# Moving two of eight weighted row sums at the end of a mixture-of-experts trunk from VectorE to GpSimd

**Trace summary.** One profiled execution on the slowest core, in us unless ns is written; L12 is line 12 of the kernel. 1 busy time (PEld: TensorE's weight loads), 2 busy tenths in 40 slices (PEclk: granted clock), 3 DMA queues, 4 the chain that ended last, 5 costly groups with the idle time before them and its releaser, 6 DMA issues.

```text
span 906.6 us, 15450 instructions
## 1 busy us (share of the span) xinstructions
PE 829.3 (91%) x5319; PEld 573.5 (63%) x5320; DVE 331.0 (37%) x608; ACT 200.2 (22%) x295; POOL 153.5 (17%) x241
## 2 busy tenths in 40 slices
PE   7999999999999999998998999999999999878850
PEld 6888878888888888895554555455545555434420
DVE  3799996841555246257111101111011111010107
ACT  4633435141542224141000000000000000000003
POOL 4231801000230000010311122112211122211100
PEclk9999999999999999999999999999999999999985
DMA  8693321833234938558999999999999999999966
GB/s 263 130 195 97 115 71 21 173 94 97 90 94 146 418 130 309 226 207 330 399 417 422 419 421 422 424 423 425 423 422 425 421 422 426 422 423 426 420 249 241
DMA packets 71744, 265.19 MB, mean 292 GB/s; under 512 B 29526, under 2 KB 30550, under 8 KB 54516
## 3 DMA queue, kind: packets, MB, share of 16 engines
q1 hardware_dynamic: 65428, 254.10, 73.9%
q0 software_dynamic: 6128, 10.45, 3.1%
q10 hardware_dynamic: 144, 0.02, 0.0%
HBM read 256.59 MB, written 16.52 MB: 301 GB/s over the span
## 4 chain that ended last, share of the span: by engine, by line
PE 75%; SPq 10%; DMA 6%; DVE 5%; issue 2%; ACT 1%; POOL 0%; DVEq 0%; POOLq 0%; ACTq 0%
PE ps L1070 35%; PE ps L465 19%; PE ps L481 10%; SPq L448 7%; DMA slot_x<-in_exp_w_gate 5%; PE ps L1055 2%; SPq L446 2%; PE ps L1047 1%; PE ps L471 1%; DVE pair L709 1%; DVE pair L704 1%; DMA ssm<-choice_rows 1%; DVE hl L754 1%; PE ps L1215 1%; PE ps L591 1%
## 5 line engine op out<-in xcount | busy, mean ns | idle before, releaser
L704 DVE TENSOR_TENSOR pair<-pair,ps 128x256 f32<-128x256 f32 x32 | 13.5, 421 | 338.7 <-PE ps L465 338.7
L1070 PE MATMUL ps<-h_hi,w_hi 128*128 128x512 f32 x280 | 109.2, 390 | 0.0
L1070 PE MATMUL ps<-h_hi,w_lo 128*128 128x512 f32 x280 | 109.0, 389 | 0.0
L1070 PE MATMUL ps<-h_lo,w_hi 128*128 128x512 f32 x280 | 108.9, 389 | 0.0
L1497 DVE TENSOR_TENSOR w_lo<-raw,w_hi 128x1024 fp32r<-128x1024 f32 x56 | 71.7, 1283 | 99.7 <-ACT w_hi L1301 99.0
L1301 ACT CAST w_hi<-raw 128x1024 fp32r<-128x1024 f32 x59 | 61.8, 1050 | 189.4 <-PE ps L1070 189.4
L465 PE MATMUL ps<-ssm,pair 128*64 128x256 f32 x832 | 94.5, 384 | 4.9 <-DMA ssm<-in_exp_w_gate 4.1
L465 PEld LDWEIGHTS ps<-ssm,pair 128*64 128x64 f32 x832 | 61.0, 139 | 42.5 <-issue 15.1
L768 ACT COPY late<-ps 128x512 f32<-128x512 f32 x35 | 20.5, 586 | 300.2 <-PE ps L481 300.2
L852 POOL DMA_INDIRECT choice_rows<-late,put_now x35 | 35.6, 1017 | 295.4 <-ACT late L768 245.8
L1070 PEld LDWEIGHTS ps<-h_hi,w_lo 128*128 128x128 f32 x280 | 52.5, 188 | 11.0
(11 more groups left out here) (334 smaller groups left out, 1217.2 us busy)
## 6 DMA issues: line engine op xcount, KB each, us to landing
ssm<-in_exp_w_gate SPq DMA_DIRECT2D x16, 2048.0 KB, 25.9
raw<-in_w_in SPq DMA_DIRECT2D x40, 512.0 KB, 4.0
au<-in_exp_w_up SPq DMA_DIRECT2D x8, 2048.0 KB, 28.7
ssm<-in_exp_w_up SPq DMA_DIRECT2D x8, 2048.0 KB, 24.9
ssm<-in_exp_w_down SPq DMA_DIRECT2D x8, 2048.0 KB, 25.2
hl<-in_exp_w_down SPq DMA_DIRECT2D x8, 2048.0 KB, 28.6
slot_x<-in_exp_w_gate SPq DMA_DIRECT2D x8, 2048.0 KB, 32.1
raw<-in_exp_w_down SPq DMA_DIRECT2D x8, 2048.0 KB, 31.2
```

Source lines behind the costliest of these rows:

```text
L704: nc.vector.tensor_tensor(act_cols, silu_cols, up_now, ALU.mult).then_inc(act_ready, 1)
L1070: t = nc.tensor.matmul(bank, lhs, rhs, start=k == 0 and n == 0, stop=k == 2 * count - 1 and n == 2)
```

**Timings so far.**

| what | value |
|---|---|
| median of 3 runs | 907.28 us (905.81 to 907.66) |
| profiled execution | 908.32 us, span 906.6 us |
| TensorE matmul busy | 829.3 us (91%) |
| VectorE busy | 331.0 us (37%) |
| ScalarE busy | 200.2 us (22%) |
| GpSimd busy | 153.5 us (17%) |

**Computes.**

```python
g_val, g_idx = lax.top_k(g_probs, 1)                  # one group of 4
e_val, e_idx = lax.top_k(e_sel, EXPERT_TOP_K)         # two experts inside it
e_w = jax.nn.softmax(e_val, axis=-1) * g_val
...
for e in range(N_EXPERTS):
    y = (jax.nn.silu(t @ w_gate[e]) * (t @ w_up[e])) @ w_down[e]
    out = out + combine[:, e:e + 1] * y
...
x = x + hier_moe(h2, ...)
return rmsnorm(x, norm_final_g)    # y = x * rsqrt(mean(x*x) + eps) * g
```

**Change tried.** For token tiles 2 and 3 GpSimd multiplies the first choice's rows by their weights in place and adds them to the residual; VectorE waits for that (`first_sums`) and adds only the second choice. VectorE's sums thus are two each for tiles 0 and 1 and one each for tiles 2 and 3, counted in `SUMS`. ScalarE runs a root on one column of `eps` before the loop, so the table of the root is loaded there. The reciprocal of the norm is counted by the engine's own step semaphore in place of `fin_step`.

```diff
+        first_sums = sem("first_sums")
+        SUMS = (2, 4, 5, 6)
...
-                nc.vector.reciprocal(stat[:, 24 + i:25 + i], stat[:, 20 + i:21 + i]).then_inc(fin_step, 1)
-                v.wait_ge(fin_step, i + 1)
+                then(nc.vector.reciprocal(stat[:, 24 + i:25 + i], stat[:, 20 + i:21 + i]))
...
             for i in range(NT):
-                for c in range(2):
+                if i >= 2:
+                    v.wait_ge(first_sums, i - 1)
+                for c in range(0 if i < 2 else 1, 2):
                     v.wait_ge(picked[i][c], 16)
                     nc.vector.scalar_tensor_tensor(x3_end[:, i], picked_rows(i)[:, D * c:D * (c + 1)], wts[:, NT * c + i:NT * c + i + 1], x3_end[:, i],
                                                    ALU.mult, ALU.add).then_inc(sums_ready, 1)
-                    v.wait_ge(sums_ready, 2 * i + c + 1)
+                    v.wait_ge(sums_ready, SUMS[i] + c - 1)
...
+            nc.scalar.activation(stat[:, 62:63], eps, ACT.Sqrt)
             for i in range(NT):
-                act.wait_ge(sums_ready, 2 * i + 2)
+                act.wait_ge(sums_ready, SUMS[i])
...
             each_over(gp, over)
+            gp.wait_ge(tail_in, 16 * 2)
+            for i in range(2, NT):
+                gp.wait_ge(picked[i][0], 16)
+                first_rows = picked_rows(i)[:, 0:D]
+                then(g.tensor_scalar(first_rows, first_rows, wts[:, i:i + 1], None, ALU.mult))
+                g.tensor_tensor(x3_end[:, i], first_rows, x3_end[:, i], ALU.add).then_inc(first_sums, 1)
```

More of the change, by code:

```diff
@@ L346, in trunk @@
             sem(n) for n in ("out_stored", "tail_in", "sums_ready", "outrow_ready"))
-        fin_step = sem("fin_step")
+        first_sums = sem("first_sums")
+        SUMS = (2, 4, 5, 6)
         passed = sem("passed")
@@ L696, in experts_tensor, with experts_vector @@
             each_over(pe, over)
-        def experts_vector(v):
+        def experts_vector(v, then):
             def turn(e, first):
@@ L1916, in _ @@
             vv.tensor_copy(stat[:, 61:62], stat[:, 28:29]).then_inc(idx_ready, 1)
-            experts_vector(v)
+            experts_vector(v, then)
         @block.gpsimd
```

**Predicted.** The prediction took the chosen rows' transfers, then VectorE, to bound the end. Two sums taken off VectorE save 2.58 us, paid back by a new wait for GpSimd: no visible change, 907.8 us, range 905.7 to 910.4.

**Effect.** The edit cost 0.58% of the run time.

The changed kernel is slower: 913.05 us median of four runs (912.05 to 914.05) against 906.54 us (905.78 to 907.66) for the kernel before. The ratio is 1.0058, with a 95% interval of 1.0036 to 1.0079; of 907 us that is 5.3 us, between 3.3 and 7.2. The forecast was 907.8 us with a range of 905.7 to 910.4.

A forecast was written before the change was run, and what follows sets the result against it.

The forecast's parts named there:

- What bounds the end: End of the kernel: the chosen rows' transfers bound it first, then VectorE, nearly without gaps from 889.88 to 902.29 us.
- The scaling, taken as 1.3 us: GpSimd's weighting of a tile's first-choice rows, tiles 2 and 3: 1.3 us each, estimated from a 1.11 us cast.
- The add, taken as 2.40 us: GpSimd's add of the weighted rows to the residual, tiles 2 and 3: 2.40 us each, from its 128x1024 add.
- the forecast 0.5 us: End of the kernel: after waiting for GpSimd, the last norm ends at 904.1 us instead of 903.57, plus 0.5 us.
- The early root, given nothing: ScalarE's early table load: removes 1.28 us where the first norm waits for VectorE's sums anyway, so no gain.
- The way to slower: GpSimd's passes stretch beside VectorE: adds 3.8 us, 5.1 us a tile, kernel about 910.6 us; chance of slower 0.27.
- The sharing: VectorE beside GpSimd at the end: its operations were priced at their old lengths, sums 1.29 us, norm 1.28 us.
- the best case of the prediction: GpSimd's halves always ready in time: VectorE loses two sums, the whole 2.58 us is gained, about 904.7 us.

**Why the prediction was wrong.**

The main cause: GpSimd's four passes for two tiles, which cannot start before the rows land, take 11.2 us (891.78 to 902.98 us) and stand on the path to the end. VectorE had done all the sums and norms of that stretch at about the pace of its own 1.28 us operations; now it waits 3.14 and 2.23 us for GpSimd's adds. Of the 11.2 us, the passes alone account for 10.56: that is what they took when VectorE was held still until they were done. The forecast had allowed them 7.4 us, because it priced one of the two passes, the scaling, at less than half of what it takes. The time from the end of tile 1's last sum to the end of the last norm (the tail) grew from 11.09 to 15.56 us, and the kernel from 906.54 to 913.05 us (ratio 1.0058, 1.0036 to 1.0079).

Point by point:

- **What bounds the end.** The prediction said that the chosen rows' transfers and then VectorE set the end, and that VectorE would have to wait for GpSimd, which starts when tile 2's first choice lands. Right: the chain of waits after runs through that transfer (landed by 891.61 us, forecast 892.4) and then GpSimd. One reading was off: the prediction counted eight sums between 889.88 us and the last norm, but there are six, as tile 0's two were done before. The forecast time does not use that count.
- **The scaling, taken as 1.3 us.** This is the step that failed. The prediction gave GpSimd 3.7 us a tile, 1.3 for the scaling and 2.40 for the add. The price of the scaling came from a cast of 128x1024, 1.11 us, as if any pass with one input tensor cost GpSimd the same. The multiplication by one weight for each partition took 2.88 and 2.86 us, and the same with VectorE held still; two of them are 5.74 us in place of 2.6. With the scaling left out the kernel took 909.28 us, 1.0020 of the kernel before, and the tail was 3.1 us shorter than the changed kernel's. The kernel before held no row of such a scaling at this size; its only ones, on single columns, took between 0.20 and 1.04 us and give no price.
- **The add, taken as 2.40 us.** Right alone (2.34 us, twice, with VectorE held still); the second one met a norm of VectorE and took 2.97. The sum of both errors is 3.14 us for the scalings and 0.5 us for the adds; with the forecast 0.5 us these make 4.2 of the 4.47 us by which the tail grew.
- **The early root, given nothing.** Right: ScalarE's early root alone, with no sum moved, gave 908.26 us against 907.88 (ratio 1.0001, 0.9987 to 1.0014).
- **The way to slower.** The prediction priced it at 910.6 us, by adds that stretch to 3.8 us beside VectorE. Its 5.1 us a tile was near the 5.3 and 5.9 us measured, but by luck, as the reason was another: a scaling that is slow by itself, while the adds took 2.34 and 2.97 us. The range ended at 910.4 us, just short of this case.
- **The sharing.** The prediction left VectorE's own operations at their old length. They stretch: 2.00 and 2.14 us beside a scaling. Most of that lay under the wait and cost little here; what reached the end is at most the 0.63 us of GpSimd's second add. When GpSimd did the same passes on the same rows without anybody waiting, and VectorE kept all eight sums, the kernel took 913.53 us (1.0056 of the kernel before). With the scaling left out GpSimd's adds were always in time, and still VectorE's norm and sum beside them took 3.22 and 3.36 us and the kernel 909.28 us. So the best case of the prediction, 904.7 us with GpSimd always in time, was out of reach with passes that run beside VectorE: the 2.56 us saved is paid for in the remaining operations.

The Trainium skill's page "GPSIMD Engine Reference", section "3.1 Elementwise — side-by-side cycle accounting", has an add of 2048 float32 at 4497 ns on GpSimd and 2293 ns on VectorE; half of it, 2.25 us as an estimate, is near the 2.34 us here. In the Trainium skill, the same page's section "4.1 Engine selection" says that operations with one input run at roughly line rate on GpSimd. The scaling does not bear that out: 2.87 us for 1024 elements, more than the add, and the measurement decides.

**What to carry to other kernels.**

A multiply and add that VectorE does in one operation of 1.28 us became two GpSimd operations of 5.2 us together, so the move can pay only where GpSimd starts well ahead of the need (no run here tried that); on these rows, which land last, it could not. Price each pass on the new engine by a row of the very operation, or by a run of it alone, and not by another operation of the same size. And price what the helper does to the engine that it relieves: here GpSimd's passes, with nobody waiting for them, lengthened VectorE's operations at the end of the kernel by 5.2 us together.

**What the runs showed of the hardware.**

- GpSimd's multiplication of 128x1024 float32 by one weight for each partition took 2.86 to 2.88 us, whether it wrote in place or into another buffer and whether VectorE worked or not; once, when it began during a VectorE sum, 3.70 us. Why it is slower than an add of two tensors (2.34 us) stays open.
- A VectorE operation with two inputs in SBUF that began during a GpSimd add ended 1.09 us after the add, in all four cases: the two with the scaling left out (3.22 and 3.36 us in place of 1.28) and two sums in the run where GpSimd's passes served nobody (3.25 us each). The Trainium skill's page "SBUF — State Buffer", section "SBUF: two separate sides", says that of a GpSimd operation that reads SBUF and a VectorE operation with two inputs there, the one that starts first keeps a shared pair of ports for its whole instruction, and the other is blocked. The adds agree with it.
- Beside a scaling VectorE was held for less than the recorded operation. In all three cases where its operation began just after a scaling did, it ended 2.20 us after the scaling's start (in the changed kernel 893.98 against 891.78 us and 899.26 against 897.06), 0.66 to 0.68 us before the scaling's recorded end; and three VectorE operations that began in the last 0.43 to 0.76 us of a scaling took their usual 1.27 to 1.29 us (the norm at 899.49 us in the changed kernel is one). So the first part of a scaling holds VectorE up and the last part does not; what GpSimd does in that last part no run here tells.
- GpSimd waits as well: an add that began during a VectorE sum or norm ended 2.19 to 2.20 us after that operation, in all four cases (3.21 us with the scaling left out, 2.97 us in the changed kernel, 2.63 and 2.65 us where nobody waited for it, in place of 2.34).
